# Feed-forward stages: 13 of 22 gate and up chunks run on a pre-normalised input, with one 512-column product for the high weights

## What was changed

Gate and up chunks 0 to 7 of each feed-forward stage multiply as before. During them VectorE also makes the normalised input `XP` (gain and `rP` applied, out of the transposed input that lies in the `acc` banks) in four chunk bodies (2 to 5), ScalarE rounds it to `XN[:, 0]` in bodies 3 to 6, and VectorE writes the low part `XN[:, 1]` in bodies 6 and 7. TensorE waits once for all 17 of these increments of `xn`, ahead of chunk 8. Chunks 8 to 20 then use a high weight block once, with 512 columns (high and low input side by side), and the low weight block with 256 columns. Gate goes to a `pj` bank, up to an `acc` bank. ScalarE copies the columns of the low input to `LOW` and VectorE adds them to the others, in place of the multiplication by `rP`. In these chunks VectorE makes the low weights one chunk later. Chunk 21 runs as before. The other edits merge semaphores.

```diff
--- before.py
+++ after.py
...
-        ADDS = {"ffn": {n: FT for n in ("th", "a", "m", "hi2", "lo2")}, "na": {**attn(8, 8, 4), "oh": 8},
+        ADDS = {"ffn": {**{n: FT for n in ("th", "a", "m", "hi2", "lo2")}, "ls": KT + FT - 9, "xn": 1 + 2 * KT}, "na": {**attn(8, 8, 4), "oh": 8},
...
+        XN = nc.alloc_sbuf_tensor_at("XN", [P, 2, KT, T], F32R, offset=ar_at + (2 * FT + KT) * T * 4)
...
         def ffn(tag, s, nxt):
-            sh = FS - KT * T - 5 * T
+            sh = FS - KT * T - 7 * T
             GU = F0[:, sh:sh + 512]
             TH = F0[:, sh + 512:sh + 768]
             A = F0[:, sh + 768:sh + 1024]
             M = F0[:, sh + 1024:sh + 1280]
+            LOW = F0[:, sh + 1280:sh + 1792]
+            free = (2 * FT - 16) * T
+            XP = F0[:, free:free + KT * T].rearrange("p (k t) -> p k t", t=T)
+            RN = F0[:, free + 3 * KT * T:free + 3 * KT * T + T]
+            p0 = sum(proj_chunks(kind_) for kind_, _ in stages[:s])
+            W0 = 8
+            gain = f"{stages[s][0]}{stages[s][1]}_pre"
 
             def own(c):
                 return AR[:, c, :] if isinstance(c, int) else AR[:, bass.ds(c, 1), :].rearrange("p o t -> p (o t)")
 
+            def wide(c):
+                return not isinstance(c, int) or W0 <= c < FT - 1
+
             def pe_f(pe, w):
+                assert w.p == p0
+
                 def tiles(c, j, bank, slot):
                     tile_fm(bank, 0, slot)
                     return tile_fm(bank, 1, slot)
+
+                def both_parts(c, g, gs, it, p, ps):
+                    pe.wait_ge(w_lo, g + 1)
+                    pe.wait_ge(pj_free, p + 1)
+                    for half, bank in enumerate((pj[ps], acc[ps])):
+                        for k in range(KT):
+                            wk = slice((half * KT + k) * P, (half * KT + k + 1) * P)
+                            nc.tensor.matmul(bank[:, :], whi[:, gs, wk], XN[:, :, k, :].rearrange("p s (a b) -> p s b a", a=2),
+                                             start=k == 0, stop=False, skip_group_check=True)
+                            last = nc.tensor.matmul(bank[:, 0:T], wlo[:, gs, wk], woven(XN[:, 0, k, :]),
+                                                    start=False, stop=k == KT - 1, skip_group_check=True)
+                    last.then_inc(w_used, 1)
+
                 slices_pe(pe, w)
+                proj_pe(pe, w, W0 - 2, tiles)
+                pe.wait_ge(*at(tag, "xn", 1 + 2 * KT))
+                chunk_loop(pe, w, FT - 1 - W0, both_parts, is_proj=True)
                 proj_pe(pe, w, 1, tiles)
-                proj_pe(pe, w, FT - 3, tiles)
+                pe.wait_ge(pj_free, 3 + p0 + FT - 1)
                 out_pe(pe, w, FT, FT, tag, "lo2", nxt, alternate=True)
 
             def dve_f(dve, w):
+                def low_of(c):
+                    dve.wait_ge(*at(tag, "hi2", c + 1))
+                    nc.vector.tensor_tensor(own(c + FT), M, own(c).bitcast(F32), ALU.subtract)\
+                        .then_inc(sg(tag, "lo2"), 1)
+
                 def body(c, g, gs, it, p, ps):
-                    dve.wait_ge(w_used, g + 1)
-                    nc.vector.tensor_tensor(GU.rearrange("p (a t) -> p a t", a=2),
-                                            pj[ps][:, :].rearrange("p (a t) -> p a t", a=2),
-                                            rP[:, None, :].to_broadcast([P, 2, T]), ALU.mult).then_inc(pj_free, 1)
-                    dve_lo(dve, g, gs)
+                    deferred = not isinstance(c, int) or c > W0
+                    if deferred:
+                        low_of(c - 1)
+                    if wide(c):
+                        dve.wait_ge(*at(tag, "ls", KT + c - W0 + 1))
+                        for half, bank in enumerate((pj[ps], acc[ps])):
+                            hh = slice(half * T, (half + 1) * T)
+                            x = nc.vector.tensor_tensor(GU[:, hh], bank[:, 0:T], LOW[:, hh], ALU.add)
+                        x.then_inc(pj_free, 1)
+                    else:
+                        dve.wait_ge(w_used, g + 1)
+                        nc.vector.tensor_tensor(GU.rearrange("p (a t) -> p a t", a=2),
+                                                pj[ps][:, :].rearrange("p (a t) -> p a t", a=2),
+                                                rP[:, None, :].to_broadcast([P, 2, T]), ALU.mult).then_inc(pj_free, 1)
+                    if deferred:
+                        dve_lo(dve, g - 1, (gs + 2) % 3)
+                    if not wide(c):
+                        dve_lo(dve, g, gs)
                     dve.wait_ge(*at(tag, "th", c + 1))
                     nc.vector.scalar_tensor_tensor(A, TH, 1.0, GU[:, 0:T], ALU.add, ALU.mult)\
                         .then_inc(sg(tag, "a"), 1)
                     dve.wait_ge(*at(tag, "a", c + 1))
                     nc.vector.scalar_tensor_tensor(M, A, 0.5, GU[:, T:2 * T], ALU.mult, ALU.mult)\
                         .then_inc(sg(tag, "m"), 1)
-                    dve.wait_ge(*at(tag, "hi2", c + 1))
-                    nc.vector.tensor_tensor(own(c + FT), M, own(c).bitcast(F32), ALU.subtract)\
-                        .then_inc(sg(tag, "lo2"), 1)
-                chunk_loop(dve, w, FT, body, peel=2, is_proj=True)
+                    if not wide(c):
+                        low_of(c)
+                    if isinstance(c, int) and c == 2:
+                        nc.vector.tensor_copy(RN, mb[:, 0:T]).then_inc(sg(tag, "xn"), 1)
+                        dve.wait_ge(*at(tag, "xn", 1))
+                    if isinstance(c, int) and 2 <= c < 6:
+                        for k in (2 * c - 4, 2 * c - 3):
+                            nc.vector.scalar_tensor_tensor(XP[:, k, :], acc[k % 4][:, (k // 4) * T:(k // 4 + 1) * T],
+                                                           v(gain, k), RN, ALU.mult, ALU.mult).then_inc(sg(tag, "xn"), 1)
+                    if isinstance(c, int) and c in (6, 7):
+                        for k in range(4 * (c - 6), 4 * (c - 5)):
+                            dve.wait_ge(*at(tag, "ls", k + 1))
+                            nc.vector.tensor_tensor(XN[:, 1, k, :], XP[:, k, :], XN[:, 0, k, :].bitcast(F32),
+                                                    ALU.subtract).then_inc(sg(tag, "xn"), 1)
+                chunk_loop(dve, w, FT, body, peel=W0 + 1, is_proj=True, last=True)
                 out_dve(dve, w, FT)
 
             def act_f(act, w):
                 def body(c, g, gs, it, p, ps):
-                    if not isinstance(c, int) or c != 1:
+                    if wide(c):
+                        act.wait_ge(w_used, g + 1)
+                        for half, bank in enumerate((pj[ps], acc[ps])):
+                            x = nc.scalar.activation(LOW[:, half * T:(half + 1) * T], bank[:, T:2 * T], ACT.Copy)
+                        x.then_inc(sg(tag, "ls"), 1)
+                    elif c != 1:
                         act_hi(act, g, gs, it, c)
                     if isinstance(c, int) and c == 0:
                         act_hi(act, g + 1, (g + 1) % 3, (g + 1) // 3, c)
                     act.wait_ge(pj_free, p + 4)
                     nc.scalar.activation(TH, GU[:, 0:T], ACT.Tanh, scale=0.5).then_inc(sg(tag, "th"), 1)
+                    if wide(c):
+                        act_hi(act, g, gs, it, c)
                     act.wait_ge(*at(tag, "m", c + 1))
                     nc.scalar.activation(own(c), M, ACT.Copy).then_inc(sg(tag, "hi2"), 1)
-                chunk_loop(act, w, FT, body, peel=2, is_proj=True)
+                    if isinstance(c, int) and 3 <= c < 7:
+                        for k in (2 * c - 6, 2 * c - 5):
+                            act.wait_ge(*at(tag, "xn", k + 2))
+                            nc.scalar.activation(XN[:, 0, k, :], XP[:, k, :], ACT.Copy).then_inc(sg(tag, "ls"), 1)
+                chunk_loop(act, w, FT, body, peel=W0 + 1, is_proj=True, last=True)
                 out_act(act, w, s, FT)
+
             return pe_f, dve_f, act_f
...
-                    sp.dma_start(MK, c_dram("na_mask")).then_inc(Mx("tm"), 16)
+                    sp.dma_start(MK, c_dram("na_mask")).then_inc(Mx("tl0"), 16)
...
-                    gp.wait_ge(Mx(f"tl{ps_}"), 16)
+                    gp.wait_ge(Mx(f"tl{ps_}"), 16 if ps_ else 32)
...
-                gp.wait_ge(Mx("tm"), 16)
...
-            nc.vector.memset(AR[:, 0:2, :].bitcast(F32), 0.0).then_inc(sem("zeroed"), 1)
-            nc.vector.memset(nt[:, :], 0.0).then_inc(pj_free, 3)
+            nc.vector.memset(AR[:, 0:2, :].bitcast(F32), 0.0).then_inc(pj_free, 1)
+            nc.vector.memset(nt[:, :], 0.0).then_inc(pj_free, 2)
...
-            pe.wait_ge(sem("zeroed"), 1)
+            pe.wait_ge(pj_free, 3)
```

## The computation

```python
def rms_norm(x, g):
    y = xf * lax.rsqrt(jnp.mean(xf * xf, axis=-1, keepdims=True) + RMS_EPS)
    return (y * g.astype(jnp.float32)).astype(x.dtype)

def swiglu(x, w_gate, w_up, w_down):          # x: 256 x 1024, w_gate and w_up: 1024 x 2816, w_down: 2816 x 1024
    return (jax.nn.silu(x @ w_gate) * (x @ w_up)) @ w_down
```

## Where the time went without the edit

| | before |
|---|---|
| median time | 1913.02 us |
| profiled execution: its time, its span | 1916.54 us, 1914.8 us |
| TensorE matmuls busy | 1866.3 us (97%), 15800 instructions |
| VectorE busy | 1339.3 us (70%), 1814 |
| ScalarE busy | 921.6 us (48%), 1255 |
| mean granted TensorE clock | 0.994 |
| L304, ScalarE, high part of a chunk | mean 1913 ns |
| L311, VectorE, low part of a chunk | mean 2291 ns |
| L884, VectorE, 128x512 times `rP` | mean 686 ns, x132 |
| L909, ScalarE, 128x256 copy | mean 419 ns, x132 |
| L895, VectorE, 128x256 subtraction | mean 425 ns, x132 |

### One profiled run, no edit

How to read it: one execution, slowest core, us unless ns; L and a number is a source line. 1 busy time by engine, 2 the same in 40 slices (tenths; PEclk the granted TensorE clock), 3 DMA queues, 4 the chain that set the end, 5 groups by cost and what they waited for, 6 DMA issues and landing times.

```text
span 1914.8 us, 38585 instructions
## 1 busy us (share of the span) xinstructions
PE 1866.3 (97%) x15800; PEld 1764.5 (92%) x15800; DVE 1339.3 (70%) x1814; ACT 921.6 (48%) x1255; POOL 84.5 (4%) x104
## 2 busy tenths in 40 slices
PE   8999999999999999999999999999999999999998
PEld 8989989999979998999998889999899888899997
DVE  6867756766777775776677687776577657777774
ACT  5554445444464444444446455444444444655442
POOL 2300000000000000000000010000000013100000
PEclk9999999999999999999999999999999999999999
DMA  7445565443425564556551224556455653354553
GB/s 295 157 164 196 186 237 181 176 177 135 182 100 190 185 229 176 181 192 230 208 187 54 113 101 158 189 191 231 158 195 196 231 193 111 122 187 154 184 200 132
DMA packets 50099, 338.13 MB, mean 177 GB/s; under 512 B 6080, under 2 KB 7232, under 8 KB 10560
## 3 DMA queue, kind: packets, MB, share of 16 engines
q1 hardware_dynamic: 45072, 319.74, 46.1%
q10 hardware_dynamic: 4912, 16.71, 2.4%
HBM read 335.38 MB, written 1.05 MB: 176 GB/s over the span
## 4 chain that ended last, share of the span: by engine, by line
PE 63%; DVE 13%; ACT 12%; issue 10%; POOL 1%; ACTq 1%; DMA 0%; DVEq 0%; POOLq 0%; SPq 0%
ACT whi L304 10%; PE pj L243 9%; PE pj L245 9%; PE pj L244 9%; PE acc L250 5%; PE acc L252 5%; PE acc L251 5%; DVE wlo L311 4%; PE pj L635 3%; PE pj L250 2%; PE pj L251 2%; PE pj L252 2%; DVE F L892 2%; DVE F L889 2%; PE pj L641 2%
## 5 line engine op out<-in xcount | busy, mean ns | idle before, releaser
L311 DVE TENSOR_TENSOR wlo<-raw,whi 128x2048 fp32r<-128x2048 f32 x285 | 651.8, 2291 | 236.2 <-ACT whi L304 235.1
L243 PE MATMUL pj<-xh,whi 128*128 128x256 f32 x2672 | 741.0, 277 | 1.2 <-DVE wlo L311 0.5
L244 PE MATMUL pj<-xl,whi 128*128 128x256 f32 x2672 | 736.0, 275 | 0.0
L245 PE MATMUL pj<-xh,wlo 128*128 128x256 f32 x2672 | 736.0, 275 | 0.0
L304 ACT ACTIVATE whi<-raw 128x2048 fp32r<-128x2048 f32 x298 | 568.1, 1913 | 325.0 <-PE acc L252 146.0
L243 PEld LDWEIGHTS pj<-xh,whi 128*128 128x128 f32 x2672 | 514.1, 192 | 6.2 <-issue 2.1
L244 PEld LDWEIGHTS pj<-xl,whi 128*128 128x128 f32 x2672 | 514.1, 192 | 0.1
L245 PEld LDWEIGHTS pj<-xh,wlo 128*128 128x128 f32 x2672 | 514.2, 192 | 0.0
L250 PE MATMUL acc<-whi,AR 128*128 128x512 f32 x656 | 254.1, 387 | 1.2 <-DVE AR L1453 0.7
L251 PE MATMUL acc<-whi,AR 128*128 128x512 f32 x656 | 249.6, 381 | 0.0
L252 PE MATMUL acc<-wlo,AR 128*128 128x512 f32 x656 | 249.6, 380 | 0.0
(11 more groups left out here) (398 smaller groups left out, 2192.8 us busy)
## 6 DMA issues: line engine op xcount, KB each, us to landing
raw<-in_wstream SPq DMA_DIRECT2D x301, 1024.0 KB, 4.8
F<-in_gains ACTq DMA_DIRECT2D x12, 512.0 KB, 5.0
XM<-in_memtok ACTq DMA_DIRECT2D x2, 1024.0 KB, 5.0
XM<-in_memin ACTq DMA_DIRECT2D x2, 1024.0 KB, 8.1
F<-in_rpb ACTq DMA_DIRECT2D x3, 512.0 KB, 3.6
F<-in_small ACTq DMA_DIRECT2D x1, 1536.0 KB, 8.0
F<-in_xin SPq DMA_DIRECT2D x2, 512.0 KB, 7.1
xt<-in_xtok SPq DMA_DIRECT2D x1, 1024.0 KB, 11.7
```

Of the source, the lines that this page charges most:

```text
L243: nc.tensor.matmul(o, wh, k_hi, start=first, stop=False, skip_group_check=True)
L244: nc.tensor.matmul(o, wh, k_lo, start=False, stop=False, skip_group_check=True)
L245: return nc.tensor.matmul(o, wl, k_hi, start=False, stop=last, skip_group_check=True)
L311: nc.vector.tensor_tensor(wlo[:, gs, :], raw[:, gs, :], whi[:, gs, :].bitcast(F32), ALU.subtract).then_inc(w_lo, 1)
```

## Measured

Run time went up by 4.5%.

| | before | after |
|---|---|---|
| median time | 1913.48 us (4 runs, 1908.68 to 1914.18) | 1998.76 us (4 runs, 1995.66 to 1999.19) |
| profiled execution: its time, its span | 1916.54 us, 1914.8 us | 1995.66 us, 1993.9 us |
| mean granted TensorE clock | 0.994 | 0.974 |
| TensorE matmuls busy, count | 1866.3 us, 15800 | 1861.8 us, 14552 |

The kernel is slower: the ratio after to before is 1.0448, with a 95% interval of 1.0434 to 1.0462, or 85.3 us by the medians.

A forecast was written before the change was run, and what follows sets the result against it. TensorE was taken as the bound where the change acts, at 5.35 us a chunk. 1913 + 97 of pauses - 9 saved = 2001 us, a few more if the clock falls: 2004 us, range 1976 to 2025 us.

The forecast's parts named there:

- The main cause: Ahead of chunk 8, TensorE waits for VectorE's last four subtractions after body 7: about 16 us in six stages, 97 us.
- The length of a pause: Ahead of chunk 8: TensorE ends chunk 7 near 615.6, input ready near 632, so it stands still about 16 us.
- the lag of the kernel before: At chunk 7: TensorE ends it near 615.6 us, VectorE's body of it ends near 626.5; 10.9 us.
- 5.35 us for the normalisation: Added work delaying VectorE: about 0.45 us in body 2, 0.8 in each of bodies 3 to 6, 1.7 ending body 7.
- the last four subtractions: At the end of VectorE's body of chunk 7: four subtractions at 425 ns each add 1.7 us.
- The clock: In the pauses ahead of chunk 8: a falling clock adds a few us to the 2001 us sum, about 3 us.
- The wide products save: In 78 wide chunks: one 512-column product replacing two of 256 saves 7 ns, 16 times a chunk, about 9 us.

## Looking back

### Why the prediction was right, and which terms were off

The forecast was 2004 us in a range of 1976 to 2025, slower; measured were 1998.76 us.

- **The main cause, as forecast.** TensorE stands still ahead of chunk 8 in each of the six feed-forward stages, because the last low parts of the normalised input stand at the end of VectorE's body of chunk 7, and VectorE starts this body only after TensorE has finished that chunk and trails it besides. The pauses sum to 82.9 us, 13.8 us each, against 85.3 us of loss. Two runs settle it. The kernel before with nothing but a wait for VectorE's body of chunk 7 at this place took 1983.59 us, 70.6 us more than before. The wide products alone, on the input as it was before and without this wait, took 1904.16 us, 8.8 us less than before. So neither the wide form nor, for the most part, the added work makes the kernel slow; the meeting point does. VectorE trails from the start of a stage: its body of chunk 0 begins when `rP` is there, which is when TensorE starts chunk 2. In the kernel before a body then comes every 5.47 us, one round of ScalarE's high part (1.9 us), VectorE's low part (2.3), its two gated products (0.9) and ScalarE's rounding of the result (0.4), while TensorE needs 5.35 us for a chunk, so VectorE does not catch up.
- **The length of a pause was set too high, 16 us for 13.8.** The forecast took the lag of the kernel before, 10.9 us from TensorE's end of chunk 7 to the end of VectorE's body of it, and added 5.35 us for the normalisation. Both terms were too large. The kernel with the wide products and no normalisation has its body of chunk 7 end 42.1 us after the copy of `rP`, 9.5 us after TensorE has gone on to chunk 8. Part of the difference is that the loop bodies of before (chunks 2 to 19) are written out up to chunk 8 by the change, and come every 5.38 us in place of 5.47. With the normalisation the body ends 46.2 us after the copy, so the added work delays it by 4.2 us. Some of that work falls into times in which VectorE had waited anyway: in body 7 the high weights were already there, and 0.55 us of waiting fell away. And the last four subtractions took 1.43 us back to back, not 4 x 0.425 = 1.7. Together the forecast had 14 us too much over six stages.
- **The clock was set too low, at about 3 us.** With the pauses filled by products without use the kernel took 1983.39 us, 15.4 us less than the change (12 us less in the profiled executions), at a granted clock of 1.00 instead of 0.51 in the first 3 us behind a pause. The page "TensorE: Matmul & The Clock Gate" of the Trainium skill, in Part 1 on the clock gate, says that "the default state is throttled, and activity releases the throttle". The trace agrees: the clock was at 1.00 while TensorE worked, 0.51 right behind the pause, and 1.00 again within chunk 8.
- **The wide products save what was forecast, 8 us against 9.** A pair of 512 and 256 columns starts every 0.3275 us, three products of 256 every 0.334 us, 0.107 us per chunk and 8.4 us in 78 chunks. At a granted clock of 1.00 a product of 256 columns starts every 111.4 ns and one of 512 every 216 ns, so that twice the columns cost almost twice the time. The same page of the Trainium skill, in the section "Wait — 56ns, not 53.3ns?", gives the distance of two starts at the full clock as the columns divided by 2.4 GHz and about 2.5 ns besides. At 512 columns (213.3 ns and the rest) the trace agrees, at 256 (106.7 ns) the rest is 4.7 ns, and the measurement counts.
- **A gain was overlooked, 5.5 us.** Before, VectorE's body of chunk 21, the last one, starts 7.0 us after TensorE has finished that chunk, and the down products wait for low weights (7.1 us in 18 loads). In the change it starts 0.2 us after, and the down products take 56.3 us a stage in place of 57.3. Two things let VectorE catch up, and each is enough: the pause (the kernel before with the wait alone has the 56.3 us too), and the wide chunks, where a body comes every 4.9 us as long as VectorE trails (the wide products alone have the 56.3 us without a pause).
- **A small loss was overlooked, 2 us.** In the change TensorE starts chunk 2 of a stage 0.3 us later, behind the products that make `rP`, 2.0 us in six stages. Its cause was not tested.

Together: 82.9 of pauses, 12 to 15 of clock and 2 of later starts, less 8.4 and 5.5, give 83 to 86 us; measured were 79 us between the profiled executions and 85.3 us by the medians. The forecast had 14 us too much in the pauses, 5.5 us of gain too few in the down products, and 9 to 12 us too little for the clock and 2 us for the later starts; these misses partly cancelled, and the total is closer than its terms.

That the trailing of VectorE matters also without the pause is shown by the wide chunks begun at 11 in place of 8, with the same normalisation: 1935.54 us, still 22.5 us above before, with waits of 20.9 us for low weights, which VectorE makes one chunk later in the wide chunks. Without the normalisation the wide chunks wait 4.6 us for them.

### What to carry to other kernels

A wait is priced by where the engine that must fulfil it stands in time, not by where its loop index stands: here "made while the first eight chunks run" ended 14 us after TensorE had finished them, since VectorE's body of chunk 7 started 7.6 us after TensorE had left that chunk and took 6.1 us. Before moving work beside a tight producer and consumer pair, read the lag between the two from the timeline, add the new work to it, and ask what else hangs on that lag (here the low weights). Merging products that keep their columns saves only the few ns of a start, 7 ns in 334, so such a change can pay for very little waiting.

### What the runs showed of the hardware that was not expected

- A pause of 13.8 us cost TensorE a further 2.0 us on average in the profiled execution, as the kernel with the filled pauses shows (121.6 to 123.1 us a stage against 120.1), and 2.6 us by the medians. A pause of 3.2 us also showed a lowered clock behind it, 0.82 over 9 us.
- Written out, VectorE waited 0.48 us for a ScalarE copy for which it waited 0.81 us in a hardware loop, where the tile has a register in its address. Little of this reached the time: a body came every 5.38 us in place of 5.47, as the wait for the next high weights grew from 0.55 to 0.78 us.
- A product of 256 columns starts every 111.4 ns and one of 512 every 216 ns, so two of the first cost 7 ns more than one of the second.
